# Shorter product tails, an early split of one weight tile and a held-back one in a two-layer encoder step

## What was changed

The tails of out and of the last down hold two tiles instead of three; that of xo keeps three. In the two-tile tails the statistics product of the first half stands in the middle of the first half product of the second half (`midway`), and ScalarE's and VectorE's pieces are placed anew. The second weight tile of a stage (xq 1, up 0 1, and fq 1 of the second layer) takes no turn in the three buffers: its high part goes to the area of `gate_exp`, idle then, and its low part is written over its raw buffer. GpSimd needs no buffer to come free for it, and the next load into that raw buffer waits for the products that use the tile, instead of for the split. The split of the third tile (xq 2, up 0 2, fq 2 of the second layer) waits for the last low part of the norm. The diff, cut to its core:

```diff
@@ -46,7 +46,7 @@
 CB = PAST_LEN // P
 CACHED = PAST_LEN + DEC_SEQ
 
-TAIL = KT - 3
+TAIL = {3: KT - 2, 5: KT - 3, 7: KT - 2}
 RAW, SPLIT = 2, 3
 MLP_GROUPS = D_FF // D_MODEL
 
...
@@ -157,7 +157,27 @@
           **{("gate", 2, 2 + h): ("A0", "A1") for h in range(4)}}
 
 
-IN_HALVES = {(*of, n) for of in (("out",), ("xo",), ("down", MLP_GROUPS - 1)) for n in range(TAIL, KT - 1)}
+IN_HALVES = {(*of, n) for k, of in ((3, ("out",)), (5, ("xo",)), (7, ("down", MLP_GROUPS - 1)))
+             for n in range(TAIL[k], KT - 1)}
+
+
+KEPT_RAW = {l * N_SLOTS + SLOT_OF[name]: name for l in range(DEPTH)
+            for name in (("xq", 1), ("up", 0, 1), ("fq", 1)) if l or name != ("fq", 1)}
+QUIET_BEFORE = {("xq", 2): 4, ("up", 0, 2): 6, ("fq", 2): 0}
+
+
+def split_buffers():
+
+    turns, last, buffer_of, before = 0, [None] * SPLIT, {}, {}
+    for at in range(DEPTH * N_SLOTS):
+        if at not in KEPT_RAW:
+            b = buffer_of[at] = turns % SPLIT
+            before[at], last[b] = last[b], at
+            turns += 1
+    return buffer_of, before
+
+
+BUFFER_OF, BEFORE = split_buffers()
 
 
 HG_STEP_U, HG_STEP_O = 0, 2
...
@@ -371,7 +391,9 @@
 
         x = sb("x", [P, KT, NT])
         h_hi, h_lo = sb("h_hi", [P, KT, NT], F32R), sb("h_lo", [P, KT, NT], F32R)
-        raw = sb("w_raw", [P, RAW, KT * P])
+        W = alternatives(4 * RAW * KT * P, [("w_raw", [P, RAW, KT * P], F32)], [("raw_low", [P, RAW, KT * P], F32R)])
+        raw, raw_low = W["w_raw"], W["raw_low"]
+        raw_area = sb("raw_area", [P, RAW * KT * P])
         w_hi, w_lo = sb("w_hi", [P, SPLIT, KT * P], F32R), sb("w_lo", [P, SPLIT, KT * P], F32R)
         cst = sb("constants", [P, K_END])
         masks = sb("level_masks", [P, NL, P], U8)
...
@@ -384,7 +406,9 @@
         head_rows = sb("head_rows", [P, FOX_HEADS], F32R)
         acc_rs = sb("square_sum_and_rs", [P, 2, NT])
         acc, rs, PT = acc_rs[:, 0, :], acc_rs[:, 1, :], acc_rs
-        eg = sb("gate_exp", [P, 2, NT])
+        E = alternatives(8 * NT, [("gate_exp", [P, 2, NT], F32)], [("high_kept", [P, KT * P], F32R)])
+        eg, high_kept = E["gate_exp"], E["high_kept"]
+        gate_exp_area = sb("gate_exp_area", [P, 2, NT])
         negmax, rsum, rinv = sb("negmax", [P, 64]), sb("row_sum", [P, 64]), sb("row_inv", [P, 64])
 
         RW = 8 * NT
...
@@ -635,7 +660,9 @@
             matrix, row, kt, col, cols, _ = SLOTS[s]
             at = N_SLOTS * l + s
             r = at % RAW
-            if at >= RAW:
+            if at - RAW in KEPT_RAW:
+                filled(sp, KEPT_RAW[at - RAW], l=(at - RAW) // N_SLOTS)
+            elif at >= RAW:
                 sp.wait_ge(weights_split, at - RAW + 1)
             dst = raw[:, r, :].rearrange("p (k c) -> p k c", k=kt)
             src = source(l, matrix, row, kt, col, cols)
...
@@ -688,15 +715,25 @@
                     sp_vectors(sp, l + 1), sp_columns(sp, l + 1)
 
 
+        def split_of(at):
+
+            if at in KEPT_RAW:
+                return high_kept[:, :], raw_low[:, at % RAW, :]
+            return w_hi[:, BUFFER_OF[at], :], w_lo[:, BUFFER_OF[at], :]
+
         def split_slot(pool, l, s):
             at = N_SLOTS * l + s
+            high, low = split_of(at)
             pool.wait_ge(raw_arrived[at % RAW], raw_value(at))
-            if at >= SPLIT:
-                filled(pool, last_piece(SLOTS[s - SPLIT][5][-1]), l=l - (s < SPLIT))
-            nc.gpsimd.tensor_copy(w_hi[:, at % SPLIT, :], raw[:, at % RAW, :]).then_inc(high_split, 1)
+            name = SLOTS[s][5][-1]
+            if name in QUIET_BEFORE and (name != ("fq", 2) or l):
+                pool.wait_ge(h_lo_ready, since(h_lo_ready, {0: XG0, 4: XG4, 6: XG6}[QUIET_BEFORE[name]] + NU))
+            if BEFORE.get(at) is not None:
+                user = BEFORE[at]
+                filled(pool, last_piece(SLOTS[user % N_SLOTS][5][-1]), l=user // N_SLOTS)
+            nc.gpsimd.tensor_copy(high, raw[:, at % RAW, :]).then_inc(high_split, 1)
             pool.wait_ge(high_split, at + 1)
-            nc.gpsimd.tensor_tensor(w_lo[:, at % SPLIT, :], raw[:, at % RAW, :],
-                                    w_hi[:, at % SPLIT, :].bitcast(F32), ALU.subtract).then_inc(weights_split, 1)
+            nc.gpsimd.tensor_tensor(low, raw[:, at % RAW, :], high.bitcast(F32), ALU.subtract).then_inc(weights_split, 1)
 
         def level_view(tile, lv):
             w = 2 * LEVELS[lv]
...
@@ -741,7 +778,7 @@
             c = P * results.index(name)
             if c == 0:
                 pe.wait_ge(weights_split, at + 1)
-            return [w[:, at % SPLIT, :].rearrange("p (k c) -> p k c", k=kt)[:, :, c:c + P] for w in (w_hi, w_lo)]
+            return [w.rearrange("p (k c) -> p k c", k=kt)[:, :, c:c + P] for w in split_of(at)]
 
         def gemm(pe, name, hi, lo, cols=(0, NT), wait_h=None, wait_r=None):
 
...
@@ -798,12 +835,14 @@
                     square_tile(pe, k, u - 1)
             square_tile(pe, k, NU - 1)
 
-        def half_product(pe, name, a, hi, lo):
+        def half_product(pe, name, a, hi, lo, midway=None):
             whi, wlo = slot_weights(pe, name)
             kt = whi.shape[1]
             dst = bank_free(pe, (name, a))[:, 0:HALF] if name in THIRDS else bank_free(pe, name)[:, a, 0:HALF]
             c = HALVES[a]
             for k in range(kt):
+                if midway is not None and k == kt // 2:
+                    midway()
                 pe.matmul(dst, whi[:, k, :], hi[:, k, c], start=k == 0, stop=False)
                 pe.matmul(dst, whi[:, k, :], lo[:, k, c], start=False, stop=False)
                 last = pe.matmul(dst, wlo[:, k, :], hi[:, k, c], start=False, stop=k == kt - 1)
...
@@ -813,11 +852,13 @@
 
 
             for a in range(2):
-                for t in range(TAIL, KT):
-                    half_product(pe, tail_name(k, t), a, hi, lo)
-                    if t == TAIL and a == 0 and between is not None:
+                for t in range(TAIL[k], KT):
+                    first = t == TAIL[k]
+                    half_product(pe, tail_name(k, t), a, hi, lo,
+                                 (lambda: stat_half(pe, k, 0)) if a and k != 5 and first else None)
+                    if first and a == 0 and between is not None:
                         between()
-                    if t == TAIL and a == 1:
+                    if first and a and k == 5:
                         stat_half(pe, k, 0)
 
         def stat_half(pe, k, a):
...
@@ -1381,25 +1422,30 @@
             def keep_tail(act, k, parts=None):
 
 
-                for t in range(TAIL, KT):
+                first = TAIL[k]
+                for t in range(first, KT):
                     keep_half(act, k, t, 0)
-                keep_half(act, k, TAIL, 1)
+                if k == 5:
+                    keep_half(act, k, first, 1)
                 rs_half(act, k, 0)
-                if parts is None or k == 5:
-                    keep_half(act, k, TAIL + 1, 1), keep_half(act, k, TAIL + 2, 1)
-                    if parts is not None:
-                        parts(range(0, 1))
+                if k == 5:
+                    for t in range(first + 1, KT):
+                        keep_half(act, k, t, 1)
+                    parts(range(0, 2))
                     rs_half(act, k, 1)
-                    if parts is not None:
-                        parts(range(1, NU))
-                    return
-                parts(range(0, 2))
-                keep_half(act, k, TAIL + 1, 1)
-                parts(range(2, 4))
-                keep_half(act, k, TAIL + 2, 1)
-                parts(range(4, 6))
-                rs_half(act, k, 1)
-                parts(range(6, NU))
+                    parts(range(2, NU))
+                elif parts is None:
+                    for t in range(first, KT):
+                        keep_half(act, k, t, 1)
+                    rs_half(act, k, 1)
+                else:
+                    parts(range(0, 1))
+                    keep_half(act, k, first, 1)
+                    parts(range(1, 4))
+                    keep_half(act, k, KT - 1, 1)
+                    parts(range(4, 6))
+                    rs_half(act, k, 1)
+                    parts(range(6, NU))
 
             def evacuate(act, name, out):
                 filled(act, name)
...
@@ -2278,10 +2324,9 @@
 
                 memory_tokens("memk", S["mk_tok"])
                 memory_tokens("memv", S["mv_tok"])
-                square_add(v, 3, sq, TAIL, 0), square_add(v, 3, sq, TAIL + 1, 0)
-                square_add(v, 3, sq, TAIL, 1)
+                square_add(v, 3, sq, TAIL[3], 0)
                 v.wait_ge(DMA["x_back"], since(DMA["x_back"], 16))
-                post(v, 3, V_NORM + KT, sq, {4: lambda: square_add(v, 3, sq, TAIL + 1, 1)},
+                post(v, 3, V_NORM + KT, sq, {3: lambda: square_add(v, 3, sq, TAIL[3], 1)},
                      XG4, V_NORM + 2 * KT, h_hi, h_lo, layer_now[0])
                 v.wait_ge(rs_ready, since(rs_ready, RS_AT[4]))
```

(60 more changed lines are left out.)

## The computation

```python
def rmsnorm(x, g):
    y = x * lax.rsqrt(jnp.mean(x * x, axis=-1, keepdims=True) + EPS)
    return y * g

def trunk_layer(x, ...):                       # D_MODEL 1024, D_FF 4096, 512 prompt + 32 sample tokens
    h = rmsnorm(x, g_norm[0])
    (fq, fk, fv, ff, cq, ckv, kpe, hq, hf, hi, hg, ga, gb, gc) = jnp.split(h @ w_in, idx, axis=-1)
    ...                                        # o_fox, o_mla, o_hg: three attention or recurrence branches
    merged = (jax.nn.sigmoid(ga) * (o_fox @ w_branch[0]) + jax.nn.sigmoid(gb) * (o_mla @ w_branch[1])
              + jax.nn.sigmoid(gc) * (o_hg @ w_branch[2]))
    x = x + rmsnorm(merged @ w_out, g_norm[1])
    h = rmsnorm(x, g_norm[2])
    qx = (h @ w_xq).reshape(B, T, X_HEADS, X_DIM)
    ox = attend(qx, mem_k, mem_v, None, None, X_DIM ** -0.5)
    x = x + rmsnorm(ox @ w_xo, g_norm[3])
    h = rmsnorm(x, g_norm[4])
    u = jnp.square(jax.nn.relu(h @ w_up)) @ w_down
    x = x + rmsnorm(u, g_norm[5])
    return x, ...

# two layers, one after the other, over 544 tokens (the two request groups side by side)
```

## The kernel as it stood

| | |
|---|---|
| median of 3 runs | 2705.49 us (2705.19 to 2710.29) |
| the profiled execution's own time | 2704.27 us |
| its span | 2702.2 us, mean granted TensorE clock 0.97 |
| TensorE (PE) busy | 2555.8 us, 95% of the span |
| VectorE (DVE) busy | 1102.5 us, 41% |
| ScalarE (ACT) busy | 727.4 us, 27% |
| GpSimd (POOL) busy | 1212.2 us, 45% |
| one split: cast, subtraction (mean) | 1077 ns, 2539 ns |
| chain that ended last | PE 84%, DVE 9%, ACT 4%, issue 2% |

### Its profile

The page is one execution under the profiler, slowest core; times in us unless marked ns, Lnnn a source line. Parts: engine busy times, 40 slices in busy tenths (PEclk is TensorE's granted clock), DMA queues, the critical chain, the costliest instruction groups (busy, mean ns, idle before and its releaser), DMA issues.

```text
span 2702.2 us, 43647 instructions
## 1 busy us (share of the span) xinstructions
PE 2555.8 (95%) x18694; PEld 2392.0 (89%) x18694; DVE 1102.5 (41%) x1753; ACT 727.4 (27%) x1702; POOL 1212.2 (45%) x700
## 2 busy tenths in 40 slices
PE   8999999998899899999998999999998988999998
PEld 7878976997798799999998799679988987999998
DVE  6442222377645351221373311324786254311214
ACT  2053133134423430010122522321343134200112
POOL 4412521564475245665544034226544732555653
PEclk9999999999999899999999999999999998999999
DMA  5403410330243123323234133103202421233232
GB/s 173 130 22 102 110 42 17 79 90 16 73 141 94 33 70 90 92 87 86 84 103 130 33 87 94 42 24 86 75 24 94 136 85 32 74 90 88 87 87 73
DMA packets 354537, 214.61 MB, mean 79 GB/s; under 512 B 22317, under 2 KB 347241, under 8 KB 353705
## 3 DMA queue, kind: packets, MB, share of 16 engines
q1 hardware_dynamic: 320488, 179.73, 23.2%
q10 hardware_dynamic: 33856, 32.10, 3.8%
HBM read 196.09 MB, written 15.71 MB: 78 GB/s over the span
## 4 chain that ended last, share of the span: by engine, by line
PE 84%; DVE 9%; ACT 4%; issue 2%; POOL 0%; DMA 0%; SPq 0%; ACTq 0%; DVEq 0%; POOLq 0%
PE psum L765 19%; PE psum L763 19%; PE psum L764 19%; PE psum L862 2%; PE psum L901 2%; PE psum L775 2%; PE psum L807 2%; PE psum L808 2%; PE psum L809 2%; PE psum L1186 1%; PE psum L1074 1%; PE psum L997 1%; DVE square_sum_and_rs L2164 1%; PE psum L792 1%; PE psum L793 1%
## 5 line engine op out<-in xcount | busy, mean ns | idle before, releaser
L696 POOL CAST w_hi<-w_raw 128x1024 fp32r<-128x1024 f32 x318 | 342.3, 1077 | 1330.6 <-PE psum L765 1129.6
L698 POOL TENSOR_TENSOR w_lo<-w_raw,w_hi 128x1024 fp32r<-128x1024 f32 x318 | 807.5, 2539 | 25.5
L763 PE MATMUL psum<-h_hi,w_hi 128*128 128x272 f32 x2624 | 762.1, 290 | 1.2 <-DVE hg L1957 1.2
L765 PE MATMUL psum<-h_hi,w_lo 128*128 128x272 f32 x2624 | 760.6, 290 | 0.0
L764 PE MATMUL psum<-h_lo,w_hi 128*128 128x272 f32 x2624 | 755.9, 288 | 0.0
L763 PEld LDWEIGHTS psum<-h_hi,w_hi 128*128 128x128 f32 x2624 | 495.6, 189 | 4.3 <-DVE hg L1957 1.7
L764 PEld LDWEIGHTS psum<-h_lo,w_hi 128*128 128x128 f32 x2624 | 495.9, 189 | 0.7 <-issue 0.5
L765 PEld LDWEIGHTS psum<-h_hi,w_lo 128*128 128x128 f32 x2624 | 494.6, 188 | 0.0
L763 PE MATMUL psum<-r_hi,w_hi 128*128 128x272 f32 x1552 | 449.7, 290 | 6.9 <-DVE hE L2258 3.3
L765 PE MATMUL psum<-r_hi,w_lo 128*128 128x272 f32 x1552 | 451.3, 291 | 0.0
L764 PE MATMUL psum<-r_lo,w_hi 128*128 128x272 f32 x1552 | 447.5, 288 | 0.0
(11 more groups left out here) (393 smaller groups left out, 4089.9 us busy)
## 6 DMA issues: line engine op xcount, KB each, us to landing
w_raw<-in_w_in SPq DMA_DIRECT2D x116, 512.0 KB, 3.8
w_raw<-in_w_up SPq DMA_DIRECT2D x64, 512.0 KB, 4.0
w_raw<-in_w_down SPq DMA_DIRECT2D x64, 512.0 KB, 4.0
w_raw<-in_w_branch SPq DMA_DIRECT2D x24, 512.0 KB, 3.4
w_raw<-in_w_out SPq DMA_DIRECT2D x16, 512.0 KB, 4.0
x_kept<-x SPq DMA_DIRECT2D x2, 2176.0 KB, 8.5
x<-x_kept SPq DMA_DIRECT2D x2, 2176.0 KB, 9.2
fKc<-in_cache_fox_k ACTq DMA_DIRECT2D x4, 1024.0 KB, 8.0
```

Source lines behind the costliest of these rows:

```text
L696: nc.gpsimd.tensor_copy(w_hi[:, at % SPLIT, :], raw[:, at % RAW, :]).then_inc(high_split, 1)
L698: nc.gpsimd.tensor_tensor(w_lo[:, at % SPLIT, :], raw[:, at % RAW, :], w_hi[:, at % SPLIT, :].bitcast(F32), ALU.subtract).then_inc(weights ...
L763: pe.matmul(dst, whi[:, k, :], hi[:, k, c0:c1], start=k == 0, stop=False)
L765: last = pe.matmul(dst, wlo[:, k, :], hi[:, k, c0:c1], start=False, stop=k == kt - 1)
```

## Expected

TensorE, busy 95% of the span, was taken as the bound. Of 4.3 us gained per boundary 2.7 remain, five times 13 us; less about 2 us, 11 us in sum: 2694 us predicted, range 2687 to 2703.

## Timing with the edit

Faster: a run takes 0.86% less time than it did.

| | before | after |
|---|---|---|
| median | 2705.89 us (4 runs) | 2683.57 us (4 runs, 2681.58 to 2684.98) |
| ratio | | 0.9914, 95% interval 0.9896 to 0.9931 |
| profiled execution: span | 2702.2 us | 2683.0 us |
| TensorE busy | 2555.8 us | 2551.6 us |
| VectorE busy | 1102.5 us | 1078.9 us |

What follows compares the result with a forecast made beforehand.

Steps and rivals of the forecast that it cites:

- the waits of 5.3 us per boundary: From each norm to the next stage, GpSimd's splits delay VectorE's first low part; TensorE waits 26.4 us at five boundaries.
- The first wait: TensorE's wait at the norm's start, estimated at about 1 us after the change, so about 4.3 us gained per boundary.
- The reload of the kept raw buffer plus its split: Behind the norm products: load 4.0 us plus split 3.6 us against the third product's 6 us, 1.6 us new wait per boundary.
- stretched sums: In the tail, GpSimd's splits stretch VectorE's sums; with the output's later norm, about 2 us go back.
- the later norm of the output: The last layer's output starts its norm later; with the stretched sums, about 2 us go back.
- The sum: Over five boundaries, 2.7 us each, 13 us gained, less about 2 us going back: 11 us.
- The strongest way to slower: Held split and late reload stack, stretched sums stall statistics: 6.5 us lost per boundary, about 2712 us; slower had chance 0.05.

## Afterwards

### Why the forecast had the direction right and the size wrong

The main cause of the 22.3 us: GpSimd's weight splits (a cast of 1.0 us and a subtraction of 2.4 us for each weight tile) no longer run beside VectorE's first pieces of the norm at the five boundaries, so TensorE's waits there fell from 26.4 us to 2.4, and with the waits went a fall of its clock. VectorE's pieces took 1.3 to 2.6 us beside a split and 0.4 to 0.5 us without. With only the third split put back beside them the kernel took 2692.18 us instead of 2683.57. The table shows every version at the five boundaries: us from the start of the tail's last product to the start of the first product behind the stage's third result, read from the timelines.

| version | xq, layer 0 | up, layer 0 | fq, layer 1 | xq, layer 1 | up, layer 1 |
|---|---|---|---|---|---|
| before | 34.1 | 33.6 | 34.8 | 34.1 | 34.0 |
| two-tile tails alone | 33.5 | 33.9 | 34.2 | 33.7 | 34.2 |
| kept tile and held split alone | 33.7 | 29.7 | 34.1 | 32.3 | 29.7 |
| the change without the hold | 31.5 | 30.3 | 32.2 | 31.3 | 30.3 |
| the change | 27.9 | 29.6 | 28.6 | 27.8 | 29.6 |
| before, idle products in four waits | 32.4 | 33.0 | 34.3 | 32.5 | 33.0 |

- *VectorE, held up by GpSimd's splits, is behind the waits of 5.3 us per boundary, and moving the splits away removes them.* Right. It is the mechanism that the versions above bear out.
- *The first wait shrinks to about 1 us.* Too cautious. What is left of the waits adds up to 2.4 us over all five boundaries, 0.5 us each. That is 2.6 us of the miss.
- *The reload of the kept raw buffer plus its split, 7.6 us, against 6 us of cover makes a new wait of 1.6 us.* Right in kind, twice too large: the wait is 4.2 us at five boundaries, 0.84 us each, another 3.8 us. The term was mis-sized because the load is released by the last norm product of the second tile (861.9 at xq), and four statistics products, 1.08 us, still come before the third product starts its 6 us (862.8).
- *About 2 us go back to stretched sums and the later norm of the output.* Near in size, by luck. The wait for a square sum, 0.8 us, is in the 2.4 us above, TensorE waited 0.9 us for the squares against 0.8 before, and from the start of the tail's last product to the end the kernel took 17.0 us after and 16.9 before: next to nothing. What came back lay elsewhere, 3.0 us: 1.5 us behind fq of the second layer, where GpSimd's later splits lie otherwise against VectorE's next pieces (from its first emptying of fq to its last VectorE took 19.2 us instead of 16.3), 0.9 us for `mv_tok`, which the two-tile tails alone have as well, and 0.6 us for the held split.
- *The sum held only waits.* This is the step that failed most. It counted the idle time, not what it does to the products behind it. The clock fell to 1.2 GHz during each wait or at its end and stayed there for 3 to 7 us; products that start every 0.125 us started every 0.227 us. From the first norm product to the last it took 104.6 us in all before (21.4, 20.0, 21.8, 21.4, 20.0) and 96.3 us after (19.4, 18.6, 20.3, 19.4, 18.6). These 8.3 us were in no term. That the clock has a price was tested: with TensorE kept busy through four of the waits by products whose result is not used, and nothing else changed, the kernel before took 2698.50 us instead of 2706.42, ratio 0.9969 (0.9957 to 0.9981). By the trace 1.6 of the 2.0 us at xq are then the clock; the rest is put down to VectorE's longer lead, which is not shown. At up it is 0.6 and 1.0 us, most of it in statistics products ahead of the norm products.
- *The strongest way to slower, the held split and the late reload stacking on TensorE's path.* It did not come: the held split ended in time but for 0.3 us at each up, and the reload cost 0.84 us a boundary.

The parts don't add, and the table shows where. The two-tile tails alone gave 2703.75 us, the kept tile and the held split alone 2696.99 us, together 12 us of the 22. At the two up boundaries, whose tail keeps three tiles, the kept tile and the held split did all of it alone, 29.7 us against 29.6. At the other three, behind the tails that the change shortens, each part alone left 32.3 to 34.2 us and both together 27.8 to 28.6. With three tiles held through the tail at xq of layer 0 the first split starts at 834.3 and VectorE's norm at 836.2, so both early splits land on VectorE's first pieces.

Two things stay open. The five boundaries of the table became 27.1 us shorter in the traces; 2.4 us of new waits outside them (fq and `mv_tok`) leave 24.7 us, but the spans differ by only 19.2 us and the medians by 22.3. The 5.5 us between lie in stretches that the change doesn't touch, where half-clock stretches lie at other places: one near 1722 to 1735 us of the kernel after, which the kernel before does not have at these products, made them 5.3 us longer. Nothing tested whether that is chance. And the kernel with products in its waits is 7.9 us faster in the medians, but only 4.3 us in the span of its trace.

### What to carry to other kernels

When two engines that hold each other up share a boundary, look for background work of the one beside the first, latency-bound instructions of the other: here the same splits, only earlier or later, made most of 22 us. Then look at what they run beside now: 1.5 us came back at a later stage. Price a wait of TensorE together with the clock that it loses for the products behind it, by reading the granted clock in the stretch that follows. And try such parts together as well as one by one, and read each variant boundary by boundary: here each alone gave 3 and 9 us, both gave 22, and the 9 us lay for the most part at the two boundaries where the other part changes nothing.

### What the runs showed of the hardware

An instruction of VectorE that reads two SBUF operands took the length of the GpSimd instruction beside it: 1.27 us beside a cast of 1.27 us and 2.61 us beside a subtraction of 2.45 us, against 0.43 and 0.50 us without one. GpSimd lost far less: its subtraction took 2.41 to 2.47 us beside them and 2.37 us alone, its cast 1.25 to 1.28 us against 1.04. VectorE's copies out of PSUM (128x512), which read no SBUF operand, were not held up: they took 0.68 to 0.69 us each beside the same splits.

Useless products made a kernel faster: eleven of them in each of four waits, 44 in all, took 7.9 us off 2706.42 us. TensorE's granted clock then stayed at 1.00 in stretches where it had been 0.51 to 0.61, and in the trace the four boundaries became 4.9 us shorter.
